# A ring of nine slots, and a quarter of the expert query weights that stays on chip

## The chip, the cores and the metric

One core of a Trainium2 chip runs the whole program in one launch. TensorE (PE), VectorE (DVE), ScalarE (ACT), GpSimd (POOL) and SyncE (SP) each work through a list of instructions in order and wait for one another by semaphores; 16 DMA engines move data between HBM and the on-chip memory. The metric is the device time of an execution in microseconds, the median of some runs.

## The reference, cut to what matters

Two layers of a hybrid trunk over 512 latent tokens of width 1024, in float32. Layer 0 mixes by differential attention (with 256 context tokens in the keys) beside a spatial-gating MLP, layer 1 by a Conformer convolution of 31 taps. Each layer ends in a product-key expert layer (PEER), which is where nearly all bytes come from:

```python
q = (xb @ wq).reshape(n, 8, 2, 128)                  # expert queries, wq 1024 x 2048
s = einsum('nhpd,hpkd->nhpk', q, keys)               # 128 keys on each of two sides
v1, i1 = top_k(s[:, :, 0], 16); v2, i2 = top_k(s[:, :, 1], 16)
cand = v1[..., :, None] + v2[..., None, :]           # 16 x 16 candidates a head
top_s, pos = top_k(cand, 16); idx = (i1 * 128 + i2)[pos]
g = softmax(top_s)
act = gelu(einsum('nhkd,nd->nhk', w_down[idx], xb))
out = einsum('nhk,nhkd->nd', g * act, w_up[idx])
x = x + g2 * out                                     # g2: one modulation row a layer
```

Each token takes 8 x 16 = 128 experts of 16384, each with a row of 1024 down and 1024 up weights. The spatial gating normalizes half of its input, `vn = layer_norm(v) * g + b` with gains of 512 columns.

## The kernel before, in words

The 512 tokens are four blocks of 128, so the two layers make eight blocks of expert work, numbered 0 to 7 here. For each of a block's 128 slots (head and rank) POOL issues one indirect DMA (line 880): it fetches for the 128 tokens of the block their expert's row of 2048 floats, down and up weights in one, 1 MB into one slot of `ring`. DVE takes the dot product with the normalized tokens (line 1530), ACT makes the gated activation and a diagonal from it (lines 1156 to 1158), PE adds the up rows into PSUM by four matmuls with that diagonal in two halves (line 1845), and the last of them gives the slot back (`slots_free`), on which POOL waits before it issues the gather that many slots later. RING = 10 is how many slots there are.

All other work (norms, attention, gating, convolution, projections, and `select`, which makes the expert lists of the next block) is cut into phases with a cost weight each. `Plan.beside` deals them between the 128 gathers of a block in proportion to weight, all of them ended 12 gathers (layer 0) or 8 (layer 1) ahead of the block's end; PE follows that order, ACT and DVE one that lags by two or three slots (`later`). After the last gather `finish` multiplies the sums by the modulation row and adds them to x.

Weights come in pieces of 1 MB (half of 512 columns) through three buffers in turn, loaded by SP in the order in which they are needed; SP waits for the read of the piece that held the buffer before (lines 807 to 815). `select` of every block loads its layer's query weights anew, four quarters of two pieces. Its order of phases is SELECT (line 481): two phases for each quarter, with the scores behind.

The modulation row g2 has a tile of its own, `g2_row`, filled by the stage `gate_row` once in each layer: PE turns the vector into a row for all partitions (eight matmuls at line 1572), ACT copies it (line 906). The gating gains `vn_gain` have a tile of their own too, loaded once at the start (line 828). The first gating, ahead of any gather, borrows `g2_row` for its two tiles. The arena's first 1024 columns, `h_tile`, hold in turn the squares and the normalized tokens of a norm, a projection's row, and with `probs[0][0]` the first attention probabilities.

Of the kernel before, what the change touches and what calls it, by code (L numbers as in the profile page):

```python
# [18 lines left out]
ALU = mybir.AluOpType  # L19
# [36 lines left out]
RING = 10  # L56
# [23 lines left out]
class Chunk:  # L80


    def __init__(self, source, cols, after=None):
        self.after = after
        self.source, self.cols, self.buf, self.landed, self.before, self.last_use = source, cols, None, None, None, None
# [30 lines left out]
class Plan:  # L116
# [4 lines left out]
    BUFS = 3  # L121
    FIRST = 8
    SIDE = (8, 0, 1, 2, 3)

    def __init__(self):
        self.chunks = []
        self.units = []
        self.groups = 0
        self.counts = {}
        self.order = []  # L130
        self.mod_counts = {}
        self.turned = None
        self.keys_loaded, self.kept_keys = [0, 0], []

# [13 lines left out]
    def place(self):  # L148

        uses, fulls, n = [0] * self.DUOS, [0] * self.DUOS, 0  # L150
        last, read = {}, 0
        for at, (s, phase) in enumerate(self.order):
            for t in s.claims.get(phase, ()):
                t.bank, t.frees_before = n % self.DUOS, uses[n % self.DUOS]
                t.full_after = [fulls[t.bank] + i + 1 for i in range(t.parts)]
                uses[t.bank] += 1
                fulls[t.bank] += t.parts
                n += 1
            for c in s.dones.get(phase, ()):
# [4 lines left out]
        held, landed = [None] * self.BUFS, [0] * self.BUFS  # L164
# [51 lines left out]
    def gate_row(self, layer, sec):  # L216

        s = Stage("gate_row", layer=layer, which=sec, cost=(2,))
        s.tile = self.tile()
        s.claim(0, s.tile)  # L220
        s.mods = self.mod_counts[layer, sec]
        self.take("row_ready")
        return s
# [61 lines left out]
    def gating(self, b, first=False):  # L285
# [12 lines left out]
        s.std = self.take("std_ready")  # L298
        s.vn = self.take("vn_ready")
        s.mixed = self.take("mixed_ready")  # L300
        return s

    def attend(self, b, seen=0):
        s = Stage("attend", b=b, cost=tuple(ATTEND_COST[what] for what, h in ATTEND))
        s.qkt, s.v = self.so_far("qkt_ready"), self.so_far("v_ready")
# [76 lines left out]
    def select(self, layer, b, first=False):  # L382
# [7 lines left out]
        s.chunks = [self.pieces(WQ_CH[layer] + q) for q in range(QUARTERS)]  # L390
# [13 lines left out]
        for phase, (what, q, part) in enumerate(s.work):  # L404
            if what == "linear" and part == 0:
                s.claim(phase, s.q[q])
                s.read(s.chunks[q][0], phase, phase)
                s.read(s.chunks[q][1], phase + 1, phase + 1, s.q[q], 0)
# [30 lines left out]
    def beside(self, layer, b, makers):  # L439

        phases = phases_of(makers)
# [95 lines left out]
def make_plan():  # L537
# [8 lines left out]
    def mixer(b, left=0):  # L546
        norm = p.norm(("x", b), None, ("one", 0), (0, SH1))
        return {"n": norm, "q": p.heads("q", [b + CTX // P], Q_CH), "g": p.gating(b), "a": p.attend(b, p.so_far("topk_ready") - left),
                "p": p.project(b, "even")}
# [17 lines left out]
    def pointwise_and_odd(pair, b):  # L567
        stages = pointwise(pair)
        row = p.gate_row(1, G2)
        conv = p.conv(b)  # L570
        both = written(stages | {"v": conv}, POINTWISE_WITH_CONV, SHARED)
        return both + alone(row) + alone(conv, PAD) + alone(p.project(b, "odd")) + ffn_prep(1, b)
# [34 lines left out]
def trunk_kernel(nc, A, out):  # L607
    plan = make_plan()
    with ExitStack() as ctx:
# [12 lines left out]
        g2_row = sb("g2_row", [P, D])  # L622
# [3 lines left out]
        weights = sb("weights", [P, Plan.BUFS, PIECE])  # L626
# [13 lines left out]
        vn_gain = sb("vn_gain", [P, 2, COLS])  # L640
# [33 lines left out]
        buffers = [weights[:, i] for i in range(Plan.BUFS)]  # L674
# [23 lines left out]
        first_u, first_vn = g2_row[:, 0:COLS], g2_row[:, COLS:D]  # L698
# [42 lines left out]
        landed = [sem(f"chunk_landed{i}") for i in range(Plan.BUFS)]  # L741
# [19 lines left out]
        taps_done, taps_landed = sem("taps_done"), sem("taps_landed")  # L761
        stored = sem("stored")
        sums_read = sem("sums_read")

        N_PARAMS = 10
# [26 lines left out]
        def _(sp):  # L792
# [4 lines left out]
            def load_chunk(n):  # L797
                c = plan.chunks[n]
                if c.after:
# [6 lines left out]
                    return  # L806
                if c.before:
# [20 lines left out]
            sp.dma_start(vn_gain[:], A["vn_gain"].partition_broadcast(P)).then_inc(params, 16)  # L828
# [58 lines left out]
        def _(act):  # L887
# [165 lines left out]
            def attend(s):  # L1053
                def exps(h):
                    if h == 1 and s.seen:
# [110 lines left out]
        def _(dve):  # L1166
# [143 lines left out]
            def gating(s):  # L1310
# [12 lines left out]
                step(dve.tensor_tensor(vn, vn, vn_gain[:, 0, :], ALU.mult))  # L1323
                signal("vn_ready", dve.tensor_tensor(vn, vn, vn_gain[:, 1, :], ALU.add))
# [210 lines left out]
            def finish(s):  # L1535
# [20 lines left out]
        def _(pe):  # L1556
# [46 lines left out]
            def linear_t(t, part, right, c):  # L1603
# [4 lines left out]
                for g in range(COLS // P):  # L1608
                    if g == 2:
                        ins.then_inc(piece_read, 1)  # L1610
# [48 lines left out]
            def gate_row(s):  # L1659
                pe.wait_ge(S["mod_ready"], s.mods)  # L1660
                claim(s.tile)
                rows(tile_of(s.tile), lambda k: mod[:, s.layer, s.which, k:k + 1], True, True).then_inc(full[s.tile.bank], 1)
# [146 lines left out]
            def select(s):  # L1809
                pe.wait_ge(S["ht_ready"], s.ht)  # L1810
                for what, q, part in s.work:
                    if what == "linear":
                        if part == 0:
                            work = linear_t(s.q[q], 0, h_t, s.chunks[q])
# [104 lines left out]
```

## Time and profile before

| | |
|---|---|
| median of 3 runs | 3196.8 us (3194.72 to 3198.91) |
| the profiled execution | 3199.56 us, its span 3197.8 us |
| busy share of the span | PE 74%, DVE 69%, ACT 40%, POOL 37% |
| moved by DMA | 1286.07 MB, mean 402 GB/s over the span |
| of it the gathers' queue | 1124.14 MB |
| granted TensorE clock, mean | 0.807 |

Busy time is the share of the span in which an engine executes; the chain that ended last is 35% DMA, 29% PE, 20% DVE. The first gather is issued at 273 us; what lies before is the front (modulation, keys, values, block 0 of the mixer). The blocks of gathers then begin at about 273, 652, 1020, 1395, 1769, 2149, 2500 and 2851 us.

### The profile page before, as it was taken

The numbers are of one execution on the slowest core, as the hardware profiler recorded it, in microseconds if no ns is written. First come the engines' busy times: TensorE is split into PE (matmuls) and PEld (weight loads), VectorE is DVE, ScalarE is ACT, GpSimd is POOL, SyncE is SP. The second block draws the span as 40 slices with busy tenths as digits, with TensorE's granted clock in tenths as the row PEclk, the third lists the DMA queues.
The fourth block names the chain that finished last, engine by engine and source line by source line (L and its number), as shares of the span: only waits on it lengthen the run. The fifth ranks groups of instructions, "written<-read, shape, count | busy, mean of one in ns | idle before, by whom it ended". The sixth has DMA issues, their size and how long they took to land.

```text
span 3197.8 us, 38846 instructions
## 1 busy us (share of the span) xinstructions
PE 2352.2 (74%) x13128; PEld 928.5 (29%) x13128; DVE 2212.3 (69%) x5651; ACT 1289.3 (40%) x3713; POOL 1198.3 (37%) x1076
## 2 busy tenths in 40 slices
PE   6997778576865878886785796856686666866676
PEld 2345235122431235431251252511142112511110
DVE  2315876976578556869759868599848996794444
ACT  3223454345434553533433534333343434343333
POOL 1102333344334333335433434335533543344332
PEclk9998889688986888887697897967698768967667
DMA  8787999999999999999999999999999999999997
GB/s 319 265 316 314 421 395 420 421 421 420 420 420 418 421 394 420 420 421 421 418 418 417 406 420 410 401 413 412 421 421 420 401 421 412 420 398 421 421 421 329
DMA packets 179847, 1286.07 MB, mean 402 GB/s; under 512 B 20672, under 2 KB 21568, under 8 KB 24512
## 3 DMA queue, kind: packets, MB, share of 16 engines
q0 software_dynamic: 154368, 1124.14, 85.5%
q1 hardware_dynamic: 25280, 159.45, 12.3%
q8 instruction: 103, 1.69, 0.2%
q14 instruction: 96, 0.79, 0.1%
HBM read 1281.42 MB, written 2.10 MB: 401 GB/s over the span
## 4 chain that ended last, share of the span: by engine, by line
DMA 35%; PE 29%; DVE 20%; issue 8%; ACT 7%; POOL 1%; DVEq 0%; SPq 0%; ACTq 0%; POOLq 0%
DMA ring<-in_experts,expert 33%; PE psum L1845 9%; DVE ring L1530 7%; PE psum L1599 6%; PE psum L1616 4%; PE psum L1789 3%; DVE arena L1420 3%; PE psum L1566 1%; PE psum L1580 1%; DMA weights<-in_chunks 1%; PE psum L1633 1%; POOL ring L880 1%; ACT shares_of L1157 1%; ACT diag L1158 1%; DVE arena L1448 1%
## 5 line engine op out<-in xcount | busy, mean ns | idle before, releaser
L1845 PE MATMUL psum<-ring,diag 64*64 64x512 f32 x8192 | 1422.1, 802 | 732.3 <-ACT diag L1158 728.7
L880 POOL DMA_INDIRECT ring<-in_experts,expert x1024 | 1172.6, 1145 | 1769.2 <-PE psum L1845 1627.4
L1530 DVE CUSTOM_DVE_ANT_0 ring<-ring,h 128x1024 f32<-128x1024 f32 x1024 | 1228.0, 1222 | 478.6 <-DMA ring<-in_experts,expert 458.0
L1845 PEld LDWEIGHTS psum<-ring,diag 64*64 64x64 f32 x8192 | 287.6, 161 | 1699.1 <-ACT diag L1158 1510.7
L1156 ACT ACTIVATE acts<-dots 128x1 f32<-128x1 f32 x1024 | 206.2, 201 | 1423.0 <-DVE dots L1530 1408.3
L1158 ACT ACTIVATE diag<-ident_half,shares_of 128x64 f32<-128x64 f32 x1024 | 356.2, 348 | 33.4
L1157 ACT ACTIVATE shares_of<-acts,gate 128x1 f32<-128x1 f32 x1024 | 301.5, 294 | 33.2
L1420 DVE SCALAR_TENSOR_TENSOR arena<-kept,rope_cos,arena 128x128 f32<-128x128 f32 x960 | 262.5, 344 | 0.1
L1616 PEld LDWEIGHTS psum<-arena,weights 128*128 128x128 f32 x2048 | 235.9, 193 | 50.8 <-issue 38.9
L1616 PE MATMUL psum<-arena,weights 128*128 128x128 f32 x2048 | 247.2, 280 | 2.5 <-DMA weights<-in_chunks 2.3
L906 ACT ACTIVATE arena<-psum 128x512 f32<-128x512 f32 (+2 forms) x113 | 73.7, 652 | 226.8 <-PE psum L1616 135.6
L1599 PE MATMUL psum<-weights,arena 128*128 128x512 f32 x272 | 129.8, 621 | 1.3 <-ACTq L990 1.3
L1789 PE MATMUL psum<-arena,weights 128*128 128x256 f32 x512 | 119.1, 386 | 0.2 <-ACTq L990 0.2
L1599 PE MATMUL psum<-weights,ring 128*128 128x512 f32 x240 | 112.7, 614 | 3.7 <-ACTq L945 3.7
L1566 PE MATMUL psum<-ident,arena 128*128 128x128 f32 x464 | 84.3, 336 | 34.2 <-DVEq L1425 8.5
L1789 PEld LDWEIGHTS psum<-arena,weights 128*128 128x128 f32 x512 | 94.6, 190 | 38.7 <-issue 24.4
L1156 ACT ACT_TABLE_LOAD x78 | 100.1, 1283 | 5.7 <-ACT arena L1062 2.0
L861 POOL DMA_DIRECT2D ring<-in_chunks x46 | 24.4, 533 | 199.2 <-PE psum L1633 169.0
L1566 PEld LDWEIGHTS psum<-ident,arena 128*128 128x128 f32 x464 | 66.9, 174 | 98.2 <-issue 46.0
L1530 DVE DVE_READ_ACCUMULATOR2_ANT dots<- 128x1 f32 x1024 | 83.5, 82 | 0.0
L1344 DVE TENSOR_REDUCE peak<-psum 128x1 f32<-128x768 f32 x32 | 30.5, 952 | 76.4 <-PE psum L1730 76.2
L1599 PEld LDWEIGHTS psum<-weights,arena 128*128 128x128 f32 x272 | 50.8, 197 | 79.7 <-issue 74.9
(165 smaller groups left out, 1531.6 us busy)
## 6 DMA issues: line engine op xcount, KB each, us to landing
weights<-in_chunks SPq DMA_DIRECT2D x140, 1024.0 KB, 9.7
ring<-in_chunks POOLq DMA_DIRECT2D x46, 1024.0 KB, 7.8
ring<-in_experts,expert POOLq DMA_INDIRECT x1024, 19.6
arena<-in_chunks SPq DMA_DIRECT2D x10, 512.0 KB, 10.7
x<-in_x SPq DMA_DIRECT2D x1, 2048.0 KB, 19.3
kept<-in_chunks POOLq DMA_DIRECT2D x2, 1024.0 KB, 19.3
out_x<-x SPq DMA_DIRECT2D x4, 512.0 KB
ring<-in_ctx SPq DMA_DIRECT2D x1, 1024.0 KB, 9.4
```

The costliest lines, as they stand in the source:

```text
L880: pool.indirect_dma_start(out=ring[:, k, :], out_offset=None, in_=table, in_offset=bass.IndirectOffsetOnAxis(ap=expert[:, s.b % 2, n:n + 1 ...
L906: step(act.activation(dst, src, ACT.Copy))
L1156: step(act.activation(acts[:, k:k + 1], dots[:, k:k + 1], ACT.Gelu))
L1157: step(act.activation(shares_of[:, k:k + 1], acts[:, k:k + 1], ACT.Copy, scale=gate[:, s.b % 2, n:n + 1]))
L1158: act.activation(diag[:, k, :], ident_half[:], ACT.Copy, scale=shares_of[:, k:k + 1]).then_inc(diag_ready, 1)
L1420: dve.scalar_tensor_tensor(out=acc[:, k, :], in0=z_t[:, k, w + s.b * P:w + (s.b + 1) * P], scalar=taps[:, k, w:w + 1], in1=acc[:, k, :], o ...
L1530: dve.tensor_tensor_reduce(out=ring[:, k, 0:D], in0=ring[:, k, 0:D], in1=h2[:, s.b % 2, :], scale=1.0, scalar=0.0, op0=ALU.mult, op1=ALU.a ...
L1566: ins = pe.transpose(psum[:, t.bank, k * P:(k + 1) * P], src[:, k * P:(k + 1) * P], ident[:])
L1599: ins = pe.matmul(dst, left[:, k, :], by_rows(c[k // 4])[:, k % 4, :], start=k == 0 and begin, stop=k == KD - 1, skip_group_check=not begin)
L1616: ins = pe.matmul(dst, held[:, k, g % 2 * P:(g % 2 + 1) * P], right[:, k, :], start=k == 0, stop=k == KD - 1)
L1789: ins = pe.matmul(psum[:, t.bank, 2 * g * P:2 * (g + 1) * P], by_columns(c)[:, k, g % 2 * P:(g % 2 + 1) * P], h_pair[:, k, :], start=k == ...
L1845: pe.matmul(ffn_out[rows_out, r * COLS:(r + 1) * COLS], diag[rows_in, k, :], ring[rows_in, k, D + n * COLS:D + (n + 1) * COLS], start=Fals ...
```

## The change

The ring has nine slots. Two more weight buffers hold the last quarter of the layer's query weights: `select` of block 0 loads it, those of blocks 1 to 3 read it again without a load. Room for the two buffers (16 KB in each partition) comes from the ring slot (8 KB), `g2_row` (4 KB) and `vn_gain` (4 KB). Instead of `g2_row` the row stands in `h_tile`: `gate_row` runs in each of the eight blocks, as the last phase beside its gathers, and `finish` reads it there. The gains are loaded into the same columns for each of the mixers of blocks 1 to 3, once the norm's tile has been transposed, and the attention's first exponentials, which write there too, wait for the gating's normalization (`vn_ready`). The first gating uses the space of ring slot 8 for its tiles and its gains.

```diff
-RING = 10
+RING = 9
@@ Plan
+    STAY = 2
@@ place
-                c.buf = min(range(self.BUFS), key=lambda b: last[held[b]] if held[b] else -1)
+                if c.stays is None:
+                    c.buf = min(range(self.BUFS), key=lambda b: last[held[b]] if held[b] else -1)
+                else:
+                    c.buf = self.BUFS + c.stays
@@ gating
+        if norm:
+            s.u[0].turned = norm.tile
@@ select
-        s.chunks = [self.pieces(WQ_CH[layer] + q) for q in range(QUARTERS)]
+        s.chunks = [self.pieces(WQ_CH[layer] + q) for q in range(QUARTERS - 1)]
+        if b == 0:
+            self.staying = self.pieces(WQ_CH[layer] + QUARTERS - 1)
+            for h, c in enumerate(self.staying):
+                c.stays = h
+        s.chunks.append(self.staying)
...
+                else:
+                    for h, c in enumerate(s.chunks[q]):
+                        if b == 0:
+                            s.needs.setdefault(phase + h, []).append(c)
+                        c.last_use = (s.q[q], 0)
@@ beside
-        phases = phases_of(makers)
+        phases = phases_of(makers + [lambda: alone(self.gate_row(layer, b))])
@@ second, pointwise_and_odd: no gate_row there any more
-        return alone(p.gate_row(0, G2)) + written(stages | {"s": select}, SELECT_WITH_EVEN, 0.7) + written(stages, EVEN_LEFT)
+        return written(stages | {"s": select}, SELECT_WITH_EVEN, 0.7) + written(stages, EVEN_LEFT)
@@ tiles
-        g2_row = sb("g2_row", [P, D])
-        weights = sb("weights", [P, Plan.BUFS, PIECE])
+        weights = sb("weights", [P, Plan.BUFS + Plan.STAY, PIECE])
-        vn_gain = sb("vn_gain", [P, 2, COLS])
-        first_u, first_vn = g2_row[:, 0:COLS], g2_row[:, COLS:D]
+        first_u, first_vn = store[:, 16384:16896], store[:, 16896:17408]
+        first_gain = store[:, 17408:18432].rearrange("p (a n) -> p a n", a=2)
+        vn_gain = at(0, 1024).rearrange("p (a n) -> p a n", a=2)
@@ SP, load_chunk
+                if c.turned:
+                    sp.wait_ge(full[c.turned.bank], c.turned.full_after[0])
+                    sp.dma_start(vn_gain, A["vn_gain"].partition_broadcast(P)).then_inc(gain_landed, 16)
@@ ACT, gate_row
-                if s.which == G2 and s.layer:
-                    act.wait_ge(sums_read, s.layer * NB)
-                elif s.which == G2:
-                    act.wait_ge(S["mixed_ready"], 1)
-                evacuate(g2_row[:], s.tile, tile_ap(s.tile, 1024), "row_ready")
+                if s.index:
+                    act.wait_ge(sums_read, s.index)
+                evacuate(h_tile, s.tile, tile_ap(s.tile, 1024), "row_ready")
@@ ACT, attend
+                    if h == 0 and s.b:
+                        act.wait_ge(S["vn_ready"], s.vn)
@@ DVE, gating
-                step(dve.tensor_tensor(vn, vn, vn_gain[:, 0, :], ALU.mult))
-                signal("vn_ready", dve.tensor_tensor(vn, vn, vn_gain[:, 1, :], ALU.add))
+                dve.wait_ge(gain_landed, 16 * (s.vn + 1))
+                gain = first_gain if s.first else vn_gain
+                step(dve.tensor_tensor(vn, vn, gain[:, 0, :], ALU.mult))
+                signal("vn_ready", dve.tensor_tensor(vn, vn, gain[:, 1, :], ALU.add))
@@ DVE, finish
-                                                g2_row[held, n * COLS:(n + 1) * COLS], ALU.mult))
+                                                h_tile[held, n * COLS:(n + 1) * COLS], ALU.mult))
```

## Rows read from the trace of the kernel before

**Rows 1.** Stretches: their length, busy us by engine, granted clock, DMA share, GB/s.
```profile
core 0: us, PE busy (x) PEld busy (x) DVE busy (x) ACT busy (x) POOL busy (x), PEclk, DMA share, GB/s
2900.00:3150.00 250.00, 169.47 (x800) 27.34 (x800) 122.90 (x201) 84.45 (x300) 94.58 (x100) 0.67 1.01 421
285.00:3168.00 2883.00, 2096.62 (x11936) 810.60 (x11936) 2120.26 (x5435) 1210.60 (x3556) 1163.79 (x1015) 0.79 1.01 416
```
**Rows 2.** DMA issues: destination, queue, count, KB of one, median us to landing.
```profile
weights<-in_chunks SPq DMA_DIRECT2D x140, 1024.0 KB, 9.7
...
ring<-in_experts,expert POOLq DMA_INDIRECT x1024, 19.6
...
vn_gain<-in_vn_gain SPq DMA_DIRECT2D x1, 512.0 KB, 10.5
```
**Rows 3.** Line 880, the gathers: issue to landing.
```profile
DMA to landing us min/median/max: 6.4/19.6/35.1
```
**Rows 4.** Stretches, as Rows 1: where the bandwidth falls while gathers run.
```profile
445.00:475.00 30.00, 23.36 (x156) 11.91 (x156) 15.70 (x30) 17.30 (x45) 12.11 (x10) 0.94 0.95 355
1015.00:1025.00 10.00, 7.93 (x44) 2.17 (x44) 8.42 (x16) 6.32 (x21) 5.55 (x5) 0.56 0.99 398
1135.00:1175.00 40.00, 31.73 (x194) 15.16 (x198) 21.20 (x38) 22.31 (x59) 12.84 (x12) 0.83 0.95 366
1595.00:1605.00 10.00, 10.00 (x37) 3.50 (x40) 1.23 (x2) 1.49 (x5) 1.96 (x2) 1.00 0.98 380
1745.00:1785.00 40.00, 23.96 (x144) 5.37 (x136) 34.52 (x89) 17.66 (x56) 21.23 (x18) 0.76 0.99 386
1975.00:1985.00 10.00, 7.78 (x48) 3.07 (x48) 7.77 (x13) 5.81 (x14) 4.66 (x5) 0.78 0.96 387
1995.00:2005.00 10.00, 10.00 (x39) 4.69 (x38) 1.23 (x2) 3.44 (x13) 1.87 (x2) 0.92 0.61 225
2145.00:2175.00 30.00, 20.18 (x100) 4.97 (x104) 28.22 (x64) 13.52 (x42) 13.37 (x11) 0.73 0.98 376
2485.00:2525.00 40.00, 23.96 (x123) 5.87 (x116) 37.62 (x99) 16.32 (x51) 19.70 (x16) 0.71 0.98 382
2685.00:2705.00 20.00, 19.26 (x78) 8.28 (x79) 4.07 (x8) 6.76 (x19) 4.98 (x5) 1.00 0.98 383
2835.00:2875.00 40.00, 24.26 (x131) 5.92 (x124) 37.62 (x100) 16.47 (x52) 19.96 (x16) 0.76 0.98 378
```
**Rows 5.** DVE's waits for gathers in 531:600, 881:950, 1230:1300: total, times, longest.
```profile
DVE ring L1530 <- DMA ring<-in_experts,expert: 7.5, 5, 2.5
...
DVE ring L1530 <- DMA ring<-in_experts,expert: 21.9, 12, 3.8
...
DVE ring L1530 <- DMA ring<-in_experts,expert: 10.0, 6, 3.1
```
**Rows 6.** The same waits in 2051:2130, 2388:2470, 2744:2830.
```profile
DVE ring L1530 <- DMA ring<-in_experts,expert: 2.0, 2, 1.3
...
DVE ring L1530 <- DMA ring<-in_experts,expert: 7.2, 5, 3.4
...
DVE ring L1530 <- DMA ring<-in_experts,expert: 2.1, 1, 2.1
```
**Rows 7.** Timeline of PE and ACT at the second row tile: start, us, work.
```profile
1905.50 2.05 PE L1572 MATMUL psum<-ident,mod 128*128 128x128 f32 x16
...
1907.92 1.00 ACT L906 ACTIVATE g_row<-psum 128x1024 f32<-128x1024 f32 x1
```
**Rows 8.** Timeline of SP and DVE in block 1's gating, as Rows 7.
```profile
1055.81 33.92 SPq L815 DMA_DIRECT2D weights<-in_chunks  x6
...
1086.27 0.69 DVE L1323 TENSOR_TENSOR arena<-arena,vn_gain 128x512 f32<-128x512 f32 x1
```
**Rows 9.** Stretches, as Rows 1: PE wholly busy, bandwidth barely lower.
```profile
1045.00:1055.00 10.00, 10.00 (x59) 3.76 (x52) 6.50 (x13) 7.41 (x22) 6.04 (x6) 0.87 1.01 416
1815.00:1825.00 10.00, 10.00 (x56) 5.53 (x52) 9.75 (x29) 4.88 (x16) 3.31 (x3) 0.80 1.02 419
```

More of the change, by code:

```diff
@@ L83, in __init__ @@
     def __init__(self, source, cols, after=None):
-        self.after = after
+        self.after, self.turned, self.stays = after, None, None
         self.source, self.cols, self.buf, self.landed, self.before, self.last_use = source, cols, None, None, None, None
@@ L133, in __init__ @@
         self.keys_loaded, self.kept_keys = [0, 0], []
+        self.staying = None
     def tile(self, parts=1):
@@ L163, in place @@
                     c.read_after = read
-        held, landed = [None] * self.BUFS, [0] * self.BUFS
+        held, landed = [None] * (self.BUFS + self.STAY), [0] * (self.BUFS + self.STAY)
         for at, (s, phase) in enumerate(self.order):
@@ L214, in side, with gate_row @@
         return sums, turned
-    def gate_row(self, layer, sec):
-        s = Stage("gate_row", layer=layer, which=sec, cost=(2,))
+    def gate_row(self, layer, b):
+        s = Stage("gate_row", layer=layer, b=b, cost=(2,))
         s.tile = self.tile()
         s.claim(0, s.tile)
-        s.mods = self.mod_counts[layer, sec]
+        s.index = layer * NB + b
+        s.mods = self.mod_counts[layer, G2]
         self.take("row_ready")
@@ L283, in values, with gating @@
         return s
-    def gating(self, b, first=False):
+    def gating(self, b, norm=None, first=False):
         s = Stage("gating", b=b, first=first, cost=(1.3, 1.8, 1.3, 2.5, 2))
@@ L304, in attend @@
         s = Stage("attend", b=b, cost=tuple(ATTEND_COST[what] for what, h in ATTEND))
-        s.qkt, s.v = self.so_far("qkt_ready"), self.so_far("v_ready")
+        s.qkt, s.v, s.vn = self.so_far("qkt_ready"), self.so_far("v_ready"), self.so_far("vn_ready")
         s.mixed, s.seen = self.so_far("mixed_ready") if b else 0, seen
@@ L406, in select @@
                 s.claim(phase, s.q[q])
-                s.read(s.chunks[q][0], phase, phase)
-                s.read(s.chunks[q][1], phase + 1, phase + 1, s.q[q], 0)
+                if q < QUARTERS - 1:
+                    s.read(s.chunks[q][0], phase, phase)
+                    s.read(s.chunks[q][1], phase + 1, phase + 1, s.q[q], 0)
+                else:
[3 more added lines that the diff above has]
+                        c.last_use = (s.q[q], 0)
             elif what == "scores":
@@ L547, in mixer @@
         norm = p.norm(("x", b), None, ("one", 0), (0, SH1))
-        return {"n": norm, "q": p.heads("q", [b + CTX // P], Q_CH), "g": p.gating(b), "a": p.attend(b, p.so_far("topk_ready") - left),
+        return {"n": norm, "q": p.heads("q", [b + CTX // P], Q_CH), "g": p.gating(b, norm), "a": p.attend(b, p.so_far("topk_ready") - left),
                 "p": p.project(b, "even")}
@@ L568, in pointwise_and_odd @@
         stages = pointwise(pair)
-        row = p.gate_row(1, G2)
         conv = p.conv(b)
         both = written(stages | {"v": conv}, POINTWISE_WITH_CONV, SHARED)
-        return both + alone(row) + alone(conv, PAD) + alone(p.project(b, "odd")) + ffn_prep(1, b)
+        return both + alone(conv, PAD) + alone(p.project(b, "odd")) + ffn_prep(1, b)
     def odd(b):
@@ L673, in trunk_kernel @@
         ctx_x = store[:, 6144:8192].rearrange("p (t n) -> p t n", t=CTX // P)
-        buffers = [weights[:, i] for i in range(Plan.BUFS)]
+        buffers = [weights[:, i] for i in range(Plan.BUFS + Plan.STAY)]
         def by_rows(c):
@@ L740, in trunk_kernel @@
         consts = sem("consts_ready")
-        landed = [sem(f"chunk_landed{i}") for i in range(Plan.BUFS)]
+        landed = [sem(f"chunk_landed{i}") for i in range(Plan.BUFS + Plan.STAY)]
         keys_landed = [sem("keys_landed"), sem("late_keys_landed")]
@@ L761, in trunk_kernel @@
         taps_done, taps_landed = sem("taps_done"), sem("taps_landed")
+        gain_landed = sem("gain_landed")
         stored = sem("stored")
         sums_read = sem("sums_read")
-        N_PARAMS = 10
+        N_PARAMS = 9
         def half(r):
@@ L827, in _ @@
             sp.dma_start(subln[:], A["subln"].partition_broadcast(P)).then_inc(params, 16)
[L828 removed]
+            sp.dma_start(first_gain, A["vn_gain"].partition_broadcast(P)).then_inc(gain_landed, 16)
             sp.dma_start(sgu_t[:], A["sgu_t"]).then_inc(params, 16)
@@ L1601, in linear, with linear_t @@
                 ins.then_inc(full[t.bank], 1)
-            def linear_t(t, part, right, c):
+            def linear_t(t, part, right, c, last):
                 pe.wait_ge(landed[c[0].buf], c[0].landed)
@@ L1609, in linear_t @@
                     if g == 2:
-                        ins.then_inc(piece_read, 1)
+                        if last:
+                            ins.then_inc(piece_read, 1)
                         yield
@@ L1661, in gate_row @@
                 claim(s.tile)
-                rows(tile_of(s.tile), lambda k: mod[:, s.layer, s.which, k:k + 1], True, True).then_inc(full[s.tile.bank], 1)
+                rows(tile_of(s.tile), lambda k: mod[:, s.layer, G2, k:k + 1], True, True).then_inc(full[s.tile.bank], 1)
                 yield
@@ L1813, in select @@
                         if part == 0:
-                            work = linear_t(s.q[q], 0, h_t, s.chunks[q])
+                            work = linear_t(s.q[q], 0, h_t, s.chunks[q], q < QUARTERS - 1)
                         next(work, None)
```

## The prediction

> **What bounds the kernel now.** I read three views in this order. First the table of stretches. From 285 us, when the gathers run, to 3168 us, when the last of them are under way, the 16 DMA engines are busy all the time and move 416 GB/s; the last block, which has nothing beside its gathers, moves 421 GB/s, so 421 is the rate at which this kernel's transfers run when enough of them are queued [rows 1]. Nine tenths of the span is therefore a queue of bytes, and what is left to lose is the difference of 5 GB/s: 2883 us x 5 / 421 = 34 us. Second, the DMA issues: 1024 gathers of an expert row per token (one slot of the ring each) and 140 weight pieces of 1024 KB [rows 2]. The fastest gather landed 6.4 us after its issue, the median one after 19.6 [rows 3]; the gap is what the ring of ten slots keeps queued. Third, again the stretches, cut where the bandwidth falls. There are eleven places [rows 4]; each one's loss is its length times (421 - its GB/s) / 421, for instance 30 x 66 / 421 = 4.7 us at 445 and 40 x 43 / 421 = 4.1 us at 2835, and together they are 33 us, which is all of the 34. Two kinds stand out among them: DVE nearly full (37.6 of 40 us at 2485 and at 2835, where the expert lists of the next block are made between the dot products), and PE full with DVE idle (10.0 and 1.2 of 10 us at 1595 and at 1995, where a projection's matmuls stand in front of the gathers' matmuls). In both all slots of the ring have landed, none is given back, and the DMA engines run dry. So the kernel is bound by bytes, plus eleven times at which the ring is too short.
>
> **The change, part by part.** One gather or one weight piece is 1024 KB = 1.049 MB, at 421 GB/s 2.49 us of all DMA engines.
>
> *The quarter that stays.* Each layer's select loaded all four quarters for each of four blocks; the last quarter (two pieces) is now loaded at block 0 of the layer alone. That removes 2 layers x 3 blocks x 2 = 12 loads of the 140, 12.58 MB. The gating gains lose their own buffer and are loaded anew in three of the four mixers, 3 x 512 KB = 1.57 MB. Net 11.01 MB, at 421 GB/s 26.2 us less DMA work.
>
> One sentence of the Trainium skill would price this otherwise: "DMA: Bandwidth & Descriptors", Specifications, gives a core about 358 GB/s of HBM; by it the same bytes would be worth an estimated 30.8 us, but the trace runs at 421 for 250 us on end [rows 1], so the measurement decides and nothing below uses 358.
>
> Are the 26.2 us usable? They are where DVE is waiting for gathers soon after the removed load, since it then gets them sooner. In the 70 to 80 us from each removed pair on, DVE waits 7.5, 21.9 and 10.0 us in blocks 0 to 2 [rows 5], more than the 5.0 us that a pair takes; in layer 1 it waits 2.0, 7.2 and 2.1 us [rows 6]. In two of the six places the pair is worth some 2 us and the rest turns into an idle DMA, because DVE is late by itself until the next block: 2 x (4.98 - 2.05) = 5.9 us not earned. Ends: all is earned (0), or half a pair is lost at all six (15). I take 5.9.
>
> *The ring, ten to nine.* When DVE has caught up, ten slots hold what is queued plus what DVE, ACT and PE have in hand. In a stop of the consumers the DMA goes on until the queued gathers are in; with nine slots it stops one gather, 2.49 us, sooner, and it starts again at the same moment. So each of the eleven places [rows 4] before which DVE had caught up loses 2.49 us more: 11 x 2.49 = 27.4. In the three where PE is full on a projection (1595, 1995, 2685) weight pieces are fetched in or just behind the stretch and may fill half of it: minus 3 x 1.25, so 23.7. Stretches that today just escape, with PE full and 416 and 419 GB/s [rows 9], can become new places; I count one, 2.5 us. Ends: nothing, as the last block shows no wait of the DMA engines for a slot, and below nothing I exclude, as fewer slots shorten no transfer at an equal rate; above, seven more places (one in each block that has other work), 18 x 2.49 = 45 us. I take 26.2, close to the eleven rows, since they are measured places of a full ring.
>
> *The row tile, eight times instead of twice.* Eight matmuls of PE (2.05 us) and a copy of ACT (1.00 us) per row [rows 7], six rows more, now the last phase of each block's other work and so some dozen gathers ahead of its end. The ACT copy waits for the sums of the block before, long done; DVE's product at the block's end waits for the copy, which is early enough. PE's turn stands in front of gather matmuls. Where the DMA is saturated that is hidden by the queued gathers; in the three drained block ends at 1745, 2485 and 2835 it isn't, and PE, which is idle 40% of those stretches, hides half: 3 x 1.0 = 3.0 us. Ends: 0, and 6 x 3.05 = 18.3 if nothing hides it; a gain is possible only as the two old rows go away from the starts of blocks 0 and 4, at most 2 x 3.05 = 6.1. The new phase also squeezes the list phases by some 2%, part of the same 3.0.
>
> *The gains in the row's place.* SP's load waits for the transposes of the norm, behind which all of SP's later loads stand; but it is reached only when the buffer of the first query piece is free, which is later than those transposes. In block 1's gating the fetches begin at 1055.8 and the gains are used at 1086.3 [rows 8], 30 us against 10.5 us to land [rows 2]. The first exponentials of the attention must now follow that use; they come after it in ACT's order anyway. Cost 0; with that cover gone it would be up to 10.5 us in each of three blocks. The first gating's tiles move into ring slot 8, which no gather uses before the first lists: 0.
>
> Sum: -26.2 + 5.9 + 26.2 + 3.0 = +8.9 us. The profiled execution took 3199.6 us (span 3197.8), 2.8 above the median of three, 3196.8; on the median the forecast is 3205.7, put as 3205.
>
> **The rivals.** *The slot is free (faster).* If nine slots keep the engines as full as ten, only the bytes count: -26.2 + 3.0, some 3173, and with 5.9 not earned 3179. For it: in the last block DVE waits for every gather, and a gather can land in 6.4 us where it takes 19.6 [rows 3], so six or seven queued gathers are plenty in an even flow. Against it: the eleven places [rows 4] are not an even flow. It decides for faster once fewer than four of the eleven places grow: 4 x 2.49 = 10, -26.2 + 5.9 + 10 + 3 = -7.3. The Trainium skill, "DMA: Bandwidth & Descriptors", Anatomy of one DMA, says the same by rule: about 2 us fixed plus bytes at 436 GB/s, an estimated 4.4 us for one gather, by which two or three in flight saturate and the slot costs nothing. The trace agrees that the fixed part overlaps (421 GB/s for 250 us [rows 1]) but its quickest gather took 6.4 us, and ten slots did not save the eleven places.
>
> *A wash.* Six to nine places grow, all bytes are earned: -26.2 + 3.0 + 7 x 2.49 = -5.8, to the sum with two places fewer, +3.9: 3191 to 3201.
>
> *Thin places break (much slower).* Five or more stretches such as [rows 9] become places of their own: 5 x 2.49 on top of +6.4, +19, 3216, and up to 3226 with the rows unhidden.
>
> *It doesn't do what it says*, the kept quarter being fetched again: the issues would still be 140, and the time +32; the plan loads it in block 0 alone: under 1 in 100, and left out below.
>
> **How the numbers follow.** Within 0.2% (6.4 us) of 3196.8 a measurement of this kernel can't tell a change. The forecast, from that bound at 3203 up to 3213, has 0.36; thin places 0.08; so slower 0.44. The wash has 0.30, the free slot 0.26. The range goes down to 3180, which leaves out the free slot with all bytes earned, and up to 3226.
>
> **What would show it.** Right: 128 weight issues and three or four gain loads of 512 KB, 1275 MB in all; the last block still at 421 GB/s, its gathers landing in some 17.5 instead of 20 us; from 285 on a mean near 411 GB/s instead of 416, as the loss grows from 34 by 5.9 + 26.2 + 3.0 to some 69 us of 2892 (a mean that stays at 416 would prove the free slot); the eleven places again, each some 2.5 us deeper. Wrong: the eleven places no deeper (slot term), DVE's waits after the removed pairs unchanged (bytes term), a wait of ACT or PE at the row tile or of DVE at line 1323's successor (rows, gains).

## The result: 16 us faster, and the profile after

The changed kernel took 3181.05 us in the median of five runs (3178.79 to 3184.21), the kernel before on the same chip 3197.47 (3194.72 to 3199.46): a ratio of 0.9949, 95% interval 0.9938 to 0.9960, or 16.3 us less. The forecast was 8.9 us more. The time lies in the range, at its lower end beside the rival "the slot is free". The profiled execution took 3181.48 us, its span 3179.3; before it was 3197.8, so 18.5 us have to be found.

Stretches of the kernel after first (columns as in [rows 1]), then its DMA issues:

```profile
core 0: us, PE busy (x) PEld busy (x) DVE busy (x) ACT busy (x) POOL busy (x), PEclk, DMA share, GB/s
2900.00:3130.00 230.00, 157.05 (x752) 27.37 (x752) 113.50 (x184) 79.15 (x280) 89.60 (x92) 0.68 1.01 421
285.00:3150.00 2865.00, 2083.39 (x12032) 820.00 (x12032) 2121.49 (x5434) 1215.65 (x3564) 1181.57 (x1015) 0.80 1.01 414
```

```profile
weights<-in_chunks SPq DMA_DIRECT2D x128, 1024.0 KB, 9.8
...
ring<-in_experts,expert POOLq DMA_INDIRECT x1024, 16.5
...
arena<-in_vn_gain SPq DMA_DIRECT2D x3, 512.0 KB, 13.1
```

The edit did to the transfers what was forecast: 128 weight pieces for 140, three more gain loads, the last block at the same 421 GB/s [rows 1, 2]. The mean from 285 us on is 414, where the forecast was 411 and the kernel before had 416.

An account by blocks shows where the 18.5 us are. A block runs from its first dot product to the next block's. It is "short" by its length less the time that the bytes which landed in it take at 421 GB/s (worked out from the trace's dot products and DMA packets):

```
us short in block     0     1     2     3     4     5     6     7    sum
before (ten slots)   5.3   1.2   5.8   4.8   8.7   4.2   5.7   9.4   45.1
after               13.1   2.3   4.8   7.6   9.0   4.3   8.7   2.7   52.5
nine slots alone    11.0   3.0   7.8   4.5   9.6   2.8   6.9   5.8   51.5
eight slots alone   14.7   6.1  10.7   5.0  13.3   8.6   5.8   4.0   68.4
```

The blocks move 11.0 MB less, 26.2 us, and are short by 7.4 us more: -26.2 + 7.4 = -18.8 of the measured -18.5 (these two add up to the change of the blocks' lengths by the way the account is made). Block 0 is short by 7.8 us more and the other seven together by 0.4 less; single ones among them differ by -6.7 to +3.0, since bytes can land on either side of a block's first dot product. The forecast had +35.1 (5.9 + 26.2 + 3.0) where the trace has +7.4. The experiments ask which of the three terms was wrong, and why.

### The profile page after: what moved, and what is told of

Read it like the earlier page. It is cut to its first block, busy times and chain, and to the rows that moved or that the text cites. A ratio compares the mean times of both kernels' runs of the same rounds, so it can differ in the third digit from the quotient of the medians.

```text
span 3179.3 us, 39057 instructions
## 1 busy us (share of the span) xinstructions
PE 2338.0 (74%) x13224; PEld 937.6 (29%) x13224; DVE 2213.3 (70%) x5651; ACT 1294.0 (41%) x3719; POOL 1216.7 (38%) x1076
## 4 chain that ended last, share of the span: by engine, by line
DMA 32%; PE 31%; DVE 22%; issue 8%; ACT 7%; POOL 1%; DVEq 0%; SPq 0%; ACTq 0%; POOLq 0%
DMA ring<-in_experts,expert 30%; PE psum L1872 10%; DVE ring L1556 8%; PE psum L1625 7%; PE psum L1643 4%; PE psum L1816 3%; DVE arena L1446 2%; PE psum L1606 1%; DMA weights<-in_chunks 1%; PE psum L1592 1%; PE psum L1660 1%; DVE arena L1474 1%; ACT shares_of L1181 1%; ACT diag L1182 1%; PE psum L1598 1%
## 5 line engine op out<-in xcount | busy, mean ns | idle before, releaser
L1872 PE MATMUL psum<-ring,diag 64*64 64x512 f32 x8192 | 1386.6, 782 | 718.6 <-ACT diag L1182 714.7
L903 POOL DMA_INDIRECT ring<-in_experts,expert x1024 | 1191.0, 1163 | 1735.4 <-PE psum L1872 1593.2
L1872 PEld LDWEIGHTS psum<-ring,diag 64*64 64x64 f32 x8192 | 279.9, 158 | 1651.2 <-ACT diag L1182 1476.6
L1181 ACT ACTIVATE shares_of<-acts,gate 128x1 f32<-128x1 f32 x1024 | 301.5, 294 | 33.2
L929 ACT ACTIVATE arena<-psum 128x512 f32<-128x512 f32 (+2 forms) x121 | 81.7, 676 | 223.3 <-PE psum L1643 135.8
L1370 DVE TENSOR_REDUCE peak<-psum 128x1 f32<-128x768 f32 x32 | 30.5, 953 | 79.2 <-PE psum L1757 79.1
## 6 DMA issues: line engine op xcount, KB each, us to landing
arena<-in_chunks SPq DMA_DIRECT2D x10, 512.0 KB, 10.8
arena<-in_vn_gain SPq DMA_DIRECT2D x3, 512.0 KB, 13.1
```

The lines of the kernel that those rows point to most:

```text
L903: pool.indirect_dma_start(out=ring[:, k, :], out_offset=None, in_=table, in_offset=bass.IndirectOffsetOnAxis(ap=expert[:, s.b % 2, n:n + 1 ...
L929: step(act.activation(dst, src, ACT.Copy))
L1181: step(act.activation(shares_of[:, k:k + 1], acts[:, k:k + 1], ACT.Copy, scale=gate[:, s.b % 2, n:n + 1]))
L1872: pe.matmul(ffn_out[rows_out, r * COLS:(r + 1) * COLS], diag[rows_in, k, :], ring[rows_in, k, D + n * COLS:D + (n + 1) * COLS], start=Fals ...
```

## Experiments

In each, the time of the kernel before is that of the same chip and job, and a difference in us is (ratio - 1) x that time. The ratio is the one on record, with its 95% interval; it can lie up to 2.6 us beside the quotient of the two medians, and the interval is some 3 to 5 us to either side.

**Nine slots alone.**

```
-RING = 10
+RING = 9
```

> The kernel before with nine slots and nothing else. Theory A (the prediction's slot term: each of eleven places of a full ring grows by one gather, 2.49 us, and thin places follow): some 24 to 26 us slower than before, 3221 to 3224. Theory B (the slot is cheap, since a place is shortened again by what follows it): 5 to 12 us slower, 3202 to 3209. Theory C (the slot does cost 24 or more, but the new place of the row phase gives most of it back): as A here.

Measured: 3203.34 beside 3196.84 us, ratio 1.0014 (1.0005 to 1.0023), +4.5 us. The slot costs a sixth of the 26.2 forecast. The eleven stretches of [rows 4] in the trace of this kernel, which runs at most 4 us behind the one before:

```profile
445.00:475.00 30.00, 26.06 (x167) 12.97 (x168) 15.81 (x28) 18.11 (x48) 12.20 (x11) 0.94 0.96 350
1015.00:1025.00 10.00, 7.55 (x48) 1.58 (x48) 9.51 (x21) 7.55 (x21) 4.70 (x4) 0.78 1.02 422
1135.00:1175.00 40.00, 29.57 (x174) 13.49 (x174) 21.12 (x38) 23.86 (x61) 13.66 (x12) 0.83 0.92 357
1595.00:1605.00 10.00, 10.00 (x36) 3.63 (x35) 2.64 (x6) 4.36 (x14) 1.40 (x2) 1.00 1.00 410
1745.00:1785.00 40.00, 24.73 (x144) 5.42 (x144) 36.40 (x103) 18.00 (x57) 19.73 (x17) 0.73 0.99 383
1975.00:1985.00 10.00, 6.89 (x44) 3.01 (x48) 8.78 (x20) 4.14 (x15) 2.62 (x3) 0.66 1.01 421
1995.00:2005.00 10.00, 8.95 (x44) 4.61 (x45) 2.77 (x6) 6.23 (x17) 1.76 (x2) 1.00 0.82 320
2145.00:2175.00 30.00, 15.69 (x93) 3.72 (x89) 28.44 (x66) 13.78 (x42) 14.89 (x12) 0.77 0.92 363
2485.00:2525.00 40.00, 22.64 (x128) 4.96 (x128) 38.02 (x105) 18.23 (x58) 19.78 (x16) 0.71 1.00 392
2685.00:2705.00 20.00, 18.40 (x92) 8.85 (x88) 6.17 (x10) 10.27 (x26) 3.82 (x4) 1.00 0.97 375
2835.00:2875.00 40.00, 24.02 (x132) 5.20 (x128) 37.56 (x106) 18.82 (x58) 19.08 (x17) 0.70 0.99 378
```

Their loss, length x (421 - GB/s) / 421 summed, is 30.5 us; it was 33. Within these windows no place is deeper by the forecast 2.49. What is deeper are two stretches of block 0, the first of which overlaps the window at 445 us. They are shown for the kernel before, for nine slots alone and for the kernel after:

```profile
425.00:455.00 30.00, 19.52 (x118) 8.18 (x118) 26.50 (x65) 20.68 (x47) 10.81 (x10) 0.86 1.01 409
635.00:665.00 30.00, 18.80 (x120) 3.55 (x120) 27.51 (x63) 16.21 (x51) 16.27 (x13) 0.83 1.01 421
```

```profile
425.00:455.00 30.00, 19.79 (x119) 7.37 (x118) 26.56 (x57) 20.28 (x50) 10.82 (x11) 0.84 0.96 357
635.00:665.00 30.00, 19.76 (x120) 4.72 (x120) 26.41 (x63) 15.48 (x48) 15.29 (x12) 0.74 0.99 385
```

```profile
425.00:455.00 30.00, 17.03 (x119) 6.55 (x121) 27.86 (x62) 21.13 (x51) 11.33 (x11) 0.90 0.95 366
635.00:665.00 30.00, 20.44 (x132) 7.24 (x136) 23.14 (x51) 15.36 (x46) 17.38 (x14) 0.82 0.92 360
```

By the same formula the two lose 0.9 us before, 7.1 with nine slots and 8.3 after. That is +6.3 and +7.4, as much as the two kernels are short by in the account above (+6.4 and +7.4). These are single traces: over the runs below, the two lose 0.9 to 4.1 us in six traces with ten slots and 5.3 to 8.3 in four with nine in block 0.

The first stretch runs on into the place at 445 us. Taken together, before, with nine slots and after:

```profile
425.00:475.00 50.00, 38.91 (x242) 18.26 (x246) 34.67 (x79) 31.42 (x78) 18.48 (x16) 0.88 0.98 380
```

```profile
425.00:475.00 50.00, 39.79 (x247) 17.70 (x246) 34.78 (x71) 29.94 (x77) 19.77 (x18) 0.89 0.96 353
```

```profile
425.00:475.00 50.00, 37.03 (x246) 16.66 (x245) 34.92 (x72) 30.41 (x75) 19.75 (x19) 0.93 0.93 356
```

The loss is 4.9, 8.1 and 7.7 us (4.9 to 5.8 in the six traces with ten slots, 7.5 to 8.1 in the four with nine). So this one of the eleven places begins sooner with nine slots and is some 3 us deeper, about one gather, as the forecast had it; the window of [rows 4] cuts off its early part. The second stretch, 635 to 665 us, loses nothing before and 2.6 us with nine slots. The price of the forecast is there, but at two places, both in block 0.

**Eight and seven slots alone.**

```
-RING = 10
+RING = 8
```

> The kernel before with eight slots and nothing else. Theory A (the prediction's term, about 25 us a slot; nine slots already spoke against it with 4.5 to 6.5): 3228. Theory D (what the tenth slot held was the lag of the slowest DMA engines: the first of a gather's 16 parts lands 11.0 us after the issue with ten slots and 11.1 with nine, the last after 19.1 and 16.4; a spread of 4.4 us is left at nine, so the ninth slot is half lag and half queue): 10 to 14 us over nine slots, 3214 to 3218, and a spread of some 2.5 us. Theory B (a slot is cheap whatever is behind it, 6 us each): 3209.

Measured: 3219.38 beside 3198.19 us, ratio 1.0063 (1.0049 to 1.0078), +20.1 us.

```
-RING = 10
+RING = 7
...
-        ring = sb("ring", [P, RING, 2 * D])
+        ring = sb("ring", [P, RING + 1, 2 * D])
```

> The kernel before with seven slots used for gathers (the eighth's space stays for the front). Theory A: 25 us over eight slots, 3253. Theory D: no lag is left to give, so now the full price of a slot, 25 or more over eight: 3240 to 3250. Theory B: 6 over eight, 3215.

Measured: 3261.24 beside 3198.19 us, ratio 1.0192 (1.0177 to 1.0206), +61.4 us. From slot to slot the price is 4.5, then 15.6, then 41.3 us; the last is more than the 25 that was expected at least, and more than eleven gathers (27.4). The forecast took the tenth slot to be worth a gather at each place; the ninth is nearer to that, and its price is spread over the blocks (account above: blocks 0, 1, 2, 4 and 5 each 3 to 6 us), while the tenth's is in block 0.

What separates block 0 from the others is how a gather lands. Each gather raises its semaphore sixteen times, and the trace has the time of each. The Trainium skill, "DMA: Bandwidth & Descriptors", Why a DMA increments its semaphore by 16 and not by 1, says that these are the 16 DMA engines, each reporting its own part; the traces agree so far as sixteen separate landings per gather go, and they do not number the engines. Where this text speaks of an engine that lands last, it rests on that page. Medians, us from issue to the first, 8th, 15th and 16th landing (worked out from the semaphore events):

```
                            issued 285 to 395 us         issued 1700 to 2850 us
                           1st   8th  15th  16th        1st   8th  15th  16th
before (ten slots)        19.8  20.4  22.0  22.1        9.9  10.7  13.3  19.0
nine slots alone          16.1  16.6  18.4  18.7       10.3  11.0  13.4  16.1
eight slots alone         14.6  14.9  16.8  16.8       10.2  11.1  12.6  13.7
seven slots alone         11.4  12.0  13.2  13.6        9.1   9.7  11.1  11.8
after (nine slots)        14.2  14.5  16.1  16.3       10.2  11.2  13.0  15.7
```

At first the sixteen land together, and with nine slots instead of ten all of them land 3.4 to 3.8 us sooner: the tenth slot is a queue common to all engines. Later the sixteenth part lands 5.7 us behind the fifteenth with ten slots and 2.7 behind with nine, and the other fifteen land as they did. The change is gradual: with ten slots the sixteenth is 1.5 us behind in block 1 and 2.7 in block 2. Read so, the tenth slot later only holds the queue of whichever engine is last, and in a stop of the consumers the fifteen should run dry at the same moment with nine slots as with ten. With eight, the sixteenth is 1.1 behind; with seven all sixteen land sooner by a microsecond or more, and the price of a slot is highest there. This reading was tested in two runs.

**Nine gathers under way in some blocks, ten in the others (w, x).** The buffers stay ten; the gathers of some blocks wait for one gather more.

```
-                    pool.wait_ge(slots_free, FREED * (base + n + 1))
+                    pool.wait_ge(slots_free, FREED * (base + n + (2 if s.index < 2 else 1)))
```

> The kernel before with its ten slots, but the gathers of the first two blocks wait for one gather more, so that nine are under way in blocks 0 and 1 and ten from block 2 on. In the trace of before the sixteen parts of a gather land together in block 0 (22.4 us for the 15th, 22.9 for the 16th, in 285 to 335 us) and 5 to 7 us apart from 1600 us on, and the kernel with nine slots alone lost its bandwidth in two stretches of block 0 (425 to 455 us: 409 to 357 GB/s; 635 to 665: 421 to 385). Lagging engine theory: the slot counts where the sixteen engines run together, so all of the price of nine slots (+4.5 to +6.5) is already here: ratio 1.0014 to 1.0020, some 3202 to 3203 beside 3197. Common queue theory (each full ring place costs 2.49 us, eleven places): two of the eleven lie in blocks 0 and 1, +5.0, 3202. The two agree here; they part in the run beside it.

```
-                    pool.wait_ge(slots_free, FREED * (base + n + 1))
+                    pool.wait_ge(slots_free, FREED * (base + n + (2 if s.index >= 2 else 1)))
```

> The kernel before, ten gathers under way in blocks 0 and 1 and nine from block 2 on. Nine of the eleven places of a full ring lie in blocks 2 to 7. Common queue theory: 9 x 2.49 = 22 us, 3219, ratio 1.007. Lagging engine theory: there the tenth slot only holds the queue of the engine that lands last, the other fifteen run dry at the same moment with nine, so a place costs at most a sixteenth of 2.49 us: 0 to +2 us, ratio 1.0000 to 1.0006, 3197 to 3199. A third theory, that the price of nine slots lies in all blocks alike and the places of block 0 in one profile are chance: three quarters of +4.5 to +6.5, ratio 1.0011 to 1.0015, 3200.5 to 3202.

Measured, beside 3196.68 us: the first (w) 3202.29, ratio 1.0015 (1.0006 to 1.0024), +4.8 us; the second (x) 3196.51, ratio 0.9999 (0.9990 to 1.0008), -0.3 us. The two stretches of block 0 and the landing of the gathers, of w and then of x:

```profile
425.00:455.00 30.00, 20.89 (x118) 8.95 (x118) 26.48 (x65) 20.82 (x47) 11.35 (x10) 0.82 0.98 374
635.00:665.00 30.00, 20.87 (x120) 4.67 (x112) 29.13 (x74) 15.16 (x47) 13.98 (x11) 0.73 0.99 393
```

```profile
DMA to landing us min/median/max: 6.6/19.3/30.8
```

```profile
425.00:455.00 30.00, 19.93 (x120) 7.25 (x123) 26.56 (x59) 19.72 (x49) 12.42 (x10) 0.84 0.99 396
635.00:665.00 30.00, 17.21 (x113) 4.13 (x106) 27.53 (x57) 15.47 (x48) 16.41 (x15) 0.78 1.02 421
```

```profile
DMA to landing us min/median/max: 5.8/17.3/31.1
```

All of the slot's price is in w. In x nine of the eleven places have a slot less, the median gather lands 2.3 us sooner than before [rows 3], and the time doesn't move (-3.2 to +2.6 us). Blocks 2 to 7 are short by 38.6 us before and 36.9 in x, so the DMA lost no more there with nine slots than with ten. From 1700 us on the landings of x are 9.9, 10.8, 12.9 and 16.1 us: again hardly any but the sixteenth has changed. The common queue (22 us) falls, and so does an even spread over the blocks (3 to 5 us), the latter by little. That the nine places cost nothing is measured; that the last landing's lag is the reason is read from the landings and fits both runs.

**The bytes alone (Q).** Ten slots, the twelve loads gone; from block 1 of a layer on the last quarter's queries are computed with the third quarter's weights (so the experts that two of the heads choose are others).

```
+        s.again = b > 0
+        if s.again:
+            s.chunks[QUARTERS - 1] = s.chunks[QUARTERS - 2]
...
```

> The kernel before, ten slots, without the 12 loads: from block 1 of a layer on, the last quarter of the queries is computed from the third quarter's weights, which are still in their buffers (so the experts chosen for the last heads differ), and those buffers are held two phases longer. 12.58 MB less, 29.9 us at 421 GB/s. Theory A (5.9 us not earned where DVE doesn't wait): 24 us faster, 3173. Theory B (all earned): 30 us faster, 3167. Theory C: as A.

Measured: 3166.13 beside 3196.84 us, ratio 0.9896 (0.9881 to 0.9911), -33.2 us (-38.0 to -28.5) for twelve loads that take 29.9 at 421 GB/s; the profiled span is 29.1 us shorter. All is earned; the 24 us of the forecast lie outside the interval. By blocks, 4 and 6 became 1.5 and 2.4 us shorter, near the 2.05 that the forecast allowed them, but blocks 5 and 7 became 7.8 and 3.4 us shorter, with one removed pair beside 5 and none beside 7: what block 4 and 6 can't use is used one block on.

**The kernel after with the quarter loaded in every block.**

```
-        if b == 0:
+        if b >= 0:
             self.staying = self.pieces(WQ_CH[layer] + QUARTERS - 1)
...
-                        if b == 0:
+                        if b >= 0:
                             s.needs.setdefault(phase + h, []).append(c)
```

> The changed kernel, with the last quarter fetched in every block again, into its own two buffers: all of the change but the saved bytes. The difference to the changed kernel (3181) is what 29.9 us of loads are worth at nine slots. Theory A: 24 us slower than changed, 3205. Theory B: 30 slower, 3211. Theory C: 24, 3205. Less its own difference to the run of nine slots alone is what rows and gains cost at nine slots: A +3, B 0, C -10 or more.

Measured: 3208.85 beside 3196.84 us, ratio 1.0031 (1.0019 to 1.0043), +9.9 us. With nine slots alone (+4.5) and the kernel after (-16.3) it makes a ladder: slot +4.5, then rows and gains +5.4, then the quarter -26.2. Each step is uncertain by some 4 to 5 us, so the last, for loads that take 29.9, does not tell all earned from 5.9 not earned; Q does.

**The rows alone (R), the gains alone.** First, the row tile at each block's end in the kernel before; second, the gains loaded anew in three mixers, with the attention's wait, in the kernel before.

```
-        phases = phases_of(makers)
+        phases = phases_of(makers + [lambda: alone(self.gate_row(layer, b))])
...
-                evacuate(g2_row[:], s.tile, tile_ap(s.tile, 1024), "row_ready")
+                evacuate(h_tile, s.tile, tile_ap(s.tile, 1024), "row_ready")
```

> The kernel before, ten slots, all loads, with the row made eight times into the arena as the last phase of each block, the two old rows gone. Theory A: 3 us slower. Theory B: within 2 us of before. Theory C: 10 to 18 us faster, since the phases behind the old rows and the lists come earlier.

```
+                if c.turned:
+                    sp.wait_ge(full[c.turned.bank], c.turned.full_after[0])
+                    sp.dma_start(vn_gain, A["vn_gain"].partition_broadcast(P)).then_inc(gain_landed, 16)
...
+                    if h == 0 and s.b:
+                        act.wait_ge(S["vn_ready"], s.vn)
```

> The kernel before, ten slots, all loads, with the gains loaded into the arena in three mixers and the attention waiting for them; the first gating keeps a tile of its own. If only the bytes count, 1.57 MB, 3.7 us slower: 3200.5. If the wait counts (rival), 8 us or more: 3205. If the bytes fall into places where the engines are idle anyway: 3197.

Measured: rows 3198.96 beside 3196.84 us, ratio 1.0000 (0.9991 to 1.0009); gains 3204.18 beside 3198.19, ratio 1.0014 (1.0005 to 1.0023), +4.5 us, where their 1.57 MB take 3.7. So the rows cost nothing that can be measured (-2.9 to +2.9 us), and the gains their bytes.

**Other splits of the same space.** Eight slots, and three pieces stay (the second half of the third quarter too; its load waits until the first mixer, whose tiles lie in its buffer, is done):

```
-RING = 9
+RING = 8
-    STAY = 2
+    STAY = 3
...
+                if c.stays == 2 and not c.before:
+                    sp.wait_ge(S["mixed_ready"], 1)
```

> The changed kernel with eight slots, and with the second piece of the third quarter staying on chip too, in the slot's space (6 more loads gone, 6.29 MB, 14.9 us). Theory A (25 a slot): 10 us slower than the changed kernel, 3191. Theory D (10 to 14 for the ninth slot): 1 to 5 faster, 3176 to 3180. Theory B (6 a slot): 9 faster, 3172.

Measured: 3194.94 beside 3198.19 us, ratio 0.9991 (0.9983 to 1.0000), -2.9 us: 13 more than the kernel after. Two runs took this apart, ten slots with one staying piece, and the kernel after with eight slots and nothing else changed:

```
-RING = 9
+RING = 10
-    STAY = 2
+    STAY = 1
...
```

> The kernel after, but with ten slots, which leaves room for one buffer that stays instead of two: the first half of the last quarter stays, the second half is loaded in every block as before. Six loads (6.3 MB, 14.9 us at 421 GB/s) are gone instead of twelve, and the tenth slot is back. The lagging engine theory (the tenth slot only holds the queue of the one engine that lands last, and is worth 4.5 to 6.5 us as in the kernel with nine slots alone): -14.9 x (28 to 33)/29.9 is -14 to -16, plus 4.5 for the gains, plus 0 for the rows: 3185 to 3188 beside a before of 3197, 4 to 7 above the kernel after; its gathers land with a first part near 10, a 15th near 13 and a 16th near 18 to 19 us after issue. The common queue theory of the prediction (26 us for the slot): -14.9 + 3 + 3.7 = -8 against before but 26 - 12.5 = 13 us faster than the kernel after, some 3168.

```
-RING = 9
+RING = 8
...
-        ring = sb("ring", [P, RING, 2 * D])
+        ring = sb("ring", [P, RING + 1, 2 * D])
```

> The kernel after with eight slots instead of nine, nothing else changed (the ninth slot's place stays in SBUF, unused after the first gating). In the kernel before the step from nine to eight cost 16 us; the kernel with eight slots and three staying pieces came out 14 slower than the kernel after although it loads 14.9 us less, which puts the step at 29 in the changed kernel if nothing else in it cost anything. Theory A (the step costs the same in both kernels, the other 13 are the third piece's own: its place, the early tiles and the load that waits): 16 above the kernel after, some 3197, ratio to before 1.000. Theory B (the step is dearer where less is loaded, as weight pieces cover a drained ring less): 29 above, some 3210, ratio 1.004. The common queue theory: 26 above, 3207.

Measured, beside 3199.07 us: one piece 3188.49, ratio 0.9967 (0.9955 to 0.9979), -10.6 us, 5.7 behind the kernel after, as the lagging engine theory had it; its landings from 1700 us on are 11.1, 12.0, 13.8 and 18.9 us. The six loads that the kernel after saves beyond it are worth 13.1 (half of the ladder's 26.2) to 14.9 us, so the tenth slot is worth 7 to 9 us in the changed kernel, against 4.5 alone, a difference within the intervals. Eight slots: 3203.03, ratio 1.0015 (1.0006 to 1.0024), +4.8 us, 21 behind the kernel after. That is neither the 16 nor the 29 that were set against each other: the ninth slot may be somewhat dearer in the changed kernel, though 21 and 15.6 are within their intervals of each other, and of the 14.9 us that the third staying piece should save 7.7 arrive. Where the other 7 go was not looked for. No split that was run beats the kernel after.

## Why the prediction was wrong

**The ring, +26.2: the step that failed.** It said that in a stop of the consumers the DMA "stops one gather, 2.49 us, sooner" with nine slots, at each of eleven places. That treats what the ring holds as one queue in front of all sixteen engines. Two places behave so, both in block 0: the one at 445 us, 3.2 us deeper with nine slots, and one stretch at 635 us that had just escaped and now loses 2.6, the kind of which the forecast counted one ("I count one"). In time the slot cost 4.5 us. At the nine places from block 2 on it cost nothing (x): there the tenth slot's content had become the queue of one engine that lands last, as the landings are read above. The place at 1015 us, in block 1, differs from trace to trace (398 GB/s before, 361 in x, which has ten slots there too, 422 with nine) and shows nothing. So the price of one place was about right, and the step from one place to eleven was wrong.

The sign of the warning was there. The landing of a gather [rows 3] was read as one time, 19.6 us, "what the ring of ten slots keeps queued"; but its last part is what ends it, and from 1700 us on fifteen parts of sixteen had landed by 13.3.

**The bytes, -26.2: right.** Q gave -33.2 for 29.9, the ladder -26.2 for the same loads, the gains +4.5 for 3.7; the account by blocks takes the 26.2 as given and is no proof of it.

**Bytes not earned, +5.9: wrong.** The argument was that DVE's waits after a removed pair bound its worth. These waits of the kernel after in the six stretches of [rows 5, 6] (the last has none left):

```profile
DVE ring L1556 <- DMA ring<-in_experts,expert: 5.0, 3, 3.4
```

```profile
DVE ring L1556 <- DMA ring<-in_experts,expert: 17.2, 9, 3.7
```

```profile
DVE ring L1556 <- DMA ring<-in_experts,expert: 5.1, 4, 2.2
```

```profile
DVE ring L1556 <- DMA ring<-in_experts,expert: 0.2, 1, 0.2
```

```profile
DVE ring L1556 <- DMA ring<-in_experts,expert: 3.7, 2, 3.4
```

They fell from 50.7 us together to 31.2, in layer 1 from 11.3 to 3.9. But a wait that is used up doesn't end the gain: by Q's blocks the rest comes out of the next block. "DVE is late by itself until the next block" ended the sum one block too early.

**The rows, +3.0: nothing measurable.** The last of the eight rows in the kernel after (line 1598 builds the row, line 929 copies it into the arena), and ACT's waits for line 1598:

```profile
3004.74 2.70 PE L1598 MATMUL psum<-ident,mod 128*128 128x128 f32 x16
...
3007.65 1.00 ACT L929 ACTIVATE arena<-psum 128x1024 f32<-128x1024 f32 x1
```

```profile
  PE psum L1598: 4.6, 4
```

The eight copies take 1.00 to 1.03 us each, as forecast, the matmuls of the row shown 2.70 where the forecast had 2.05; ACT waits for PE four times in all, and R is at 1.0000. The term's low end, 0, fits; its 3.0 lie at the edge of R's interval.

**The gains, 0 beyond their bytes: right.** SP's fetch and DVE's use in block 1 of the kernel after:

```profile
1054.35 0.33 SPq L838 DMA_DIRECT2D weights<-in_chunks  x1
1054.72 0.43 SPq L829 DMA_DIRECT2D arena<-in_vn_gain  x1
1058.99 28.76 SPq L838 DMA_DIRECT2D weights<-in_chunks  x5
```

```profile
1081.64 0.69 DVE L1349 TENSOR_TENSOR arena<-arena 128x512 f32<-128x512 f32 x1
```

Issued at 1054.7, landed 13.1 us later by the median, used at 1081.6: 14 us to spare.

**The chances.** The rival "the slot is free" gave 3173, or 3179 with 5.9 not earned; the time is 3181, between it and the wash (3191). It was right for blocks 2 to 7, where the tenth slot cost nothing, though not for block 0, and the 0.26 it got was too little. Its reason, that six or seven queued gathers are plenty in an even flow, held: with seven slots the last block still moves 421 GB/s (2970 to 3200 us). It says nothing of the stops, where the ninth slot was worth 15.6 us and the eighth 41.3. Its condition, "fewer than four of the eleven places grow", was met with one. One sum of the forecast does not come out as it stands: 3216 with the rows at their own upper end, 18.3 instead of 3.0, makes 3231 and not 3226; nothing here hangs on it.

## What to carry to other kernels

Before a buffer of a ring is priced by the time of one transfer, look at how the parts of one transfer land: where the last of sixteen was 5.7 us behind the fifteenth, losing a slot cost nothing, and the price came as the others landed sooner too. Price a shorter ring also at the stretches that are just full enough, not only at those that already lose bandwidth; cut the windows wide enough to show a place that begins sooner; and go by stages, since the price of the same slot was 5 us in the first two blocks and nothing in the six that followed. And bytes taken out of a queue that is full nine tenths of the span were here worth their full time, even where the consumer can't use them at once.

## What the hardware showed that was not expected

The lag of one landing out of sixteen: none at the start (22.0 and 22.1 us, gathers of 285 to 395 us), 5.7 us with ten slots later on, and with nine 2.7. The gathers of the last block still had it while all moved 421 GB/s (14.8 and 20.2 us, before). What holds one engine back was not found, nor whether it is always the same one. The Trainium skill, "DMA: Bandwidth & Descriptors", Latency and other measured facts, says that DMA engines 7 and 15 are usually slower than the rest and offers a guess at the reason; here one landing stands apart, not two (the 14th, 15th and 16th are at 12.5, 13.3 and 19.0 us), so the trace agrees that the sixteen do not land alike, does not show a pair, and cannot say which engine it is.

The price of a slot is far from even: 4.5, 15.6 and 41.3 us for the tenth, the ninth and the eighth, where each is the same 1.049 MB.
